# Gate products of three merges moved into the phase before them, and the second weight unit asked first

## The edit

The mixer makes the first two gate products of the merge behind it, in its last round of attention steps: b = 0 ahead of the last value product and b = 1 behind it, into PSUM banks 0 and 1, which the scores no longer need there. `scores_first` for ctx makes the first gate product of merge_routing after its last scores. The merges skip what is made already. In `merge`, the unit of column tile 1 is asked ahead of the two adaLN parts of column tile 0, and no longer behind them; in `merge_routing` it was the first request before.

```diff
+        merged_at = T - S
...
                     if 2 <= i < n + 2:
                         turn(i - 2)
+                    if i == n + 2:
+                        pe.wait_ge(zgd.sem, 64)
+                        pe.wait_ge(eready.sem, n)
+                        self.open_product(l, 0, merged_at, S).then_inc(opened.sem, 1)
                     if i >= 3:
                         values(i - 3)
+                    if i == n + 2:
+                        self.open_product(l, 1, merged_at, S).then_inc(opened.sem, 1)
...
+    def open_product(self, l, b, at, T):
+
+        slot = self.merge_unit(l)[0]
+        for k in range(KD):
+            m = self.nc.tensor.matmul(self.ps[:, b, 0:T], slot(0, b)[:, k, :], self.hT[:, k, at:at + T], start=k == 0, stop=k == KD - 1)
+        return m
+
     def merge(self, l, at, T, ahead, later):
...
             had = (64, 0)
+            OPENED = 2
...
                     if not first:
                         sp.wait_ge(full.sem, (d - 1) * 3)
-                    if not (first and had[s]):
+                    if first and s == 0:
+                        load(sp, 1, 1, w[1])
+                    elif not first:
                         load(sp, d, s, w[s])
                     for q in range(parts):
...
-                        for k in range(KD):
-                            nc.tensor.matmul(ps[:, b, 0:T], slot(s, b)[:, k, :], hT[:, k, at:at + T], start=k == 0, stop=k == KD - 1)
+                        if not (first and s == 0 and b < OPENED):
+                            for k in range(KD):
+                                nc.tensor.matmul(ps[:, b, 0:T], slot(s, b)[:, k, :], hT[:, k, at:at + T], start=k == 0, stop=k == KD - 1)
...
@@ merge_routing
-                        for k in range(KD):
-                            nc.tensor.matmul(ps[:, b, 0:T], slot(s, b)[:, k, :], hT[:, k, 0:T], start=k == 0, stop=k == KD - 1)
+                        if d or b:
+                            for k in range(KD):
+                                nc.tensor.matmul(ps[:, b, 0:T], slot(s, b)[:, k, :], hT[:, k, 0:T], start=k == 0, stop=k == KD - 1)
...
@@ scores_first
+            merged = self.ahead[1] if self.ahead else None
...
                 score(H1 - 1)
+                if merged:
+                    pe.wait_ge(merged.sem, 64)
+                    pe.wait_ge(copied.sem, 5)
+                    self.open_product(l, 0, 0, S).then_inc(opened.sem, 1)
```

More of the change, by code:

```diff
@@ L368, in mixer @@
                  "sfull", "mready", "eready", "pn", "tfull", "tcopied", "ofull", "od",
-                 "rowed", "rowcopied", "colturned", "colcopied", "own", "taps", "msum", "centred", "csqd", "vsum", "croot", "cnormed", "cout")
+                 "rowed", "rowcopied", "colturned", "colcopied", "own", "taps", "msum", "centred", "csqd", "vsum", "croot", "cnormed", "cout",
+                 "opened")
         with self.phase(*names) as (
@@ L376, in mixer @@
                 sfull, mready, eready, pn, tfull, tcopied, ofull, od,
-                rowed, rowcopied, colturned, colcopied, ownd, taps, msum, centred, csqd, vsum, croot, cnormed, cout):
+                rowed, rowcopied, colturned, colcopied, ownd, taps, msum, centred, csqd, vsum, croot, cnormed, cout,
+                opened):
             m_in = (m0, m1, m2)
@@ L1408, in scores_first @@
         with self.phase("loaded", "w1", "full", "copied", "sfull", "first", "rest", "dve_done", "stored0", "stored1",
-                        "m0", "m1", "m2", "m3", "rowed", "rowcopied", "colturned", "colcopied", "affd", "rooted", "scaled", "normed", "shifted", "exped", "keyed",
+                        "m0", "m1", "m2", "m3", "rowed", "rowcopied", "colturned", "colcopied", "affd", "rooted", "scaled", "normed", "shifted", "exped", "keyed", "opened",
                         ahead=ahead) as (
                 block, loaded, w1, full, copied, sfull, first, rest, dd, st0, st1, m0, m1, m2, m3, rowed, rowcopied, colturned, colcopied,
-                affd, rooted, scaled, normed, shifted, exped, keyed):
+                affd, rooted, scaled, normed, shifted, exped, keyed, opened):
+            merged = self.ahead[1] if self.ahead else None
             st, m_in = (st0, st1), (m0, m1, m2, m3)
```

## The program it belongs to

```python
def branch_merge(a_o, zf, zc, zg, lp):
    b, t, _ = zg.shape
    g = jax.nn.sigmoid(zg.astype(jnp.float32)).astype(zg.dtype).reshape(b, t, N_BRANCH, D_MODEL)
    m = (g[:, :, 0] * (a_o @ lp['wb_attn'])
         + g[:, :, 1] * (fourier_mix(zf) @ lp['wb_fnet'])
         + g[:, :, 2] * (conformer_conv(zc, lp) @ lp['wb_conv']))
    return m @ lp['w_out']

def mixer_sublayer(x, ctx, mod_x, mod_c, lp, rope, update_ctx):
    hx = modulate(rmsnorm(x, lp['g_norm1']), sh, sc)
    ...
    cq_x, zf_x, zc_x, zg_x = jnp.split(hx @ lp['w_in'][:, KV_IN:], REST_SPLITS, axis=-1)
    ...
    x = x + gt[:, None, :] * branch_merge(a_x, zf_x, zc_x, zg_x, lp)
```

## Where the time went without the edit

| what | value |
|---|---|
| time, median of 3 | 3972.9 us (3969.48 to 3974.04) |
| profiled execution, its time | 3970.92 us |
| its span | 3969.1 us |
| TensorE matmul busy | 3545.9 us, 89% |
| VectorE busy | 2652.5 us, 67% |
| ScalarE busy | 754.7 us, 19% |
| GpSimd busy | 599.3 us, 15% |
| mean granted TensorE clock | 0.946 |

### One profiled run, no edit

The page is one execution under the profiler, slowest core; times in us unless marked ns, Lnnn a source line. Parts: engine busy times, 40 slices in busy tenths (PEclk is TensorE's granted clock), DMA queues, the critical chain, the costliest instruction groups (busy, mean ns, idle before and its releaser), DMA issues. The chain is left out here.

```text
span 3969.1 us, 42057 instructions
## 1 busy us (share of the span) xinstructions
PE 3545.9 (89%) x14850; PEld 2590.4 (65%) x14850; DVE 2652.5 (67%) x5204; ACT 754.7 (19%) x1998; POOL 599.3 (15%) x521
## 2 busy tenths in 40 slices
PE   8999998799898899998998676765999999999999
PEld 4678887577687778776785232222777676777676
DVE  3654787878888767777548987777683543783543
ACT  3531216400000000005212111101101401101301
POOL 0000000023232222220003444443000000000000
PEclk9999999899999999999999998767999999999999
DMA  4566546799999999992568999999993354783343
GB/s 178 167 175 190 159 127 194 262 396 417 416 397 393 409 416 417 417 409 92 154 198 345 394 422 383 423 422 400 303 320 117 126 172 153 262 301 114 138 159 117
DMA packets 492971, 1096.67 MB, mean 276 GB/s; under 512 B 21700, under 2 KB 347332, under 8 KB 425958
## 3 DMA queue, kind: packets, MB, share of 16 engines
q1 hardware_dynamic: 381640, 503.78, 37.6%
q0 software_dynamic: 73728, 536.90, 32.8%
q10 hardware_dynamic: 37408, 53.48, 3.8%
HBM read 1078.35 MB, written 15.73 MB: 276 GB/s over the span
## 5 line engine op out<-in xcount | busy, mean ns | idle before, releaser
L1821 PE MATMUL ps<-hT,wring 128*128 128x256 f32 x2048 | 486.6, 392 | 66.8 <-DMA wring<-in_v_tab 44.6
L1821 PEld LDWEIGHTS ps<-hT,wring 128*128 128x128 f32 x2048 | 392.8, 195 | 154.2 <-issue 77.0
L1812 PE MATMUL ps<-hT,wring 128*128 128x256 f32 x2048 | 470.2, 383 | 1.5 <-DMA wring<-in_u_first 1.4
L1812 PEld LDWEIGHTS ps<-hT,wring 128*128 128x128 f32 x2048 | 383.1, 190 | 78.0 <-DMA wring<-in_u_first 28.9
L2298 PE MATMUL ps<-pairs,diag 128*128 128x512 f32 x520 | 287.9, 715 | 126.8 <-ACT diag L2394 126.8
L1886 POOL DMA_INDIRECT first_pairs<-in_uv_first_rows,eid x170 | 189.2, 1113 | 1118.9 <-DVE eid L1373 647.1
L2918 PE MATMUL ps<-wring,hff 128*128 128x512 f32 x704 | 309.4, 592 | 1.7 <-ACT hff L3148 1.7
L2298 PEld LDWEIGHTS ps<-pairs,diag 128*128 128x128 f32 x520 | 116.6, 231 | 295.3 <-ACT diag L2394 155.8
L2879 PE MATMUL ps<-wring,hT 128*128 128x256 f32 x1280 | 289.4, 379 | 0.0
L2356 POOL DMA_INDIRECT pairs<-in_uv_second,eid x172 | 205.0, 1192 | 488.7 <-DVE eid L1373 279.6
L2088 DVE CUSTOM_DVE_ANT_0 first_pairs<-first_pairs,htok 128x1024 f32<-128x1024 f32 x170 | 208.2, 1225 | 97.3 <-DMA first_pairs<-in_uv_first_rows,eid 95.2
(11 more groups left out here) (453 smaller groups left out, 5329.2 us busy)
## 6 DMA issues: line engine op xcount, KB each, us to landing
wring<-in_u_first SPq DMA_DIRECT2D x128, 512.0 KB, 14.6
wring<-in_v_tab SPq DMA_DIRECT2D x128, 512.0 KB, 11.2
room<-in_ada_w ACTq DMA_DIRECT2D x32, 1536.0 KB, 8.2
wring<-in_ffn_w_gate SPq DMA_DIRECT2D x44, 1024.0 KB, 5.5
wring<-in_ffn_w_up SPq DMA_DIRECT2D x44, 1024.0 KB, 8.0
wring<-in_ffn_w_down SPq DMA_DIRECT2D x44, 1024.0 KB, 5.0
wring<-in_w_in SPq DMA_DIRECT2D x72, 512.0 KB, 6.6
wring<-in_w_mod SPq DMA_DIRECT2D x32, 1024.0 KB, 5.5
```

Of the source, the lines that this page charges most:

```text
L1812: m = nc.tensor.matmul(ps[:, 4 + e % 2, 0:S], uslot[:, e % 3, k, :], hT[:, k, S:2 * S], start=k == 0, stop=k == KD - 1)
L1821: m = nc.tensor.matmul(ps[:, n // 2, (n % 2) * S:(n % 2 + 1) * S], vslot[:, e % 2, n * P:(n + 1) * P], act_[:, e % 3, :], start=e == 0 and ...
```

## Expected

Bound: TensorE together with what the phase boundary makes it wait for. Terms: -6 us at merge_routing, +1 in each of two plain merges, -4 in all, near 3969 us; predicted 3969.5 us, range 3960 to 3975.

## On the chip

Run time stayed within half a per cent, up by 0.21%.

The changed kernel takes 3983.2 us (median of 9, 3975.75 to 3987.53) against 3973.31 us (median of 9) of the kernel before: ratio 1.0021, 95% interval 1.0013 to 1.003. By that ratio it is slower by about 8 us (the two medians are 9.9 us apart). The profiled execution was the fastest of the nine.

The account below looks back on a forecast made before the run.

Parts of the forecast that it names:

- about 1 lost in each plain merge: Two plain merges behind the mixers: gain gone and next unit asked later, so each about 1 us slower.
- merge_routing wins 6 us: merge_routing: moved product runs at full clock, phase starts about 0.3 us later and lacks 6.2 to 6.6 us; 6 us gained.
- the saving in the plain merges is eaten up by the transfers: Plain merges: first column tile would end some 4.9 us earlier, but later-landing adaLN parts delay VectorE's folding and TensorE's reduction.
- the landing of the merge's first transfers: First merge, asked from 244.5 us on: unit (7.2 us) lands near 252.7, adaLN parts (2.2 us each) near 254.9 and 257.1.
- The reduction was forecast 17.8 us after the start: First merge: TensorE's reduction, at 261.9 us before, waits for VectorE's folding and second gate's multiplication, which ends near 262.3.
- The boundary's delay: End of the mixer: two products of 3.62 us plus last values move the merge's start from 240.7 to near 244.5 us.
- the time would end on the other side: Mixers' tails: products at half clock delay last values and merge's transfers by 3 to 4 us more each; about 3977 us.
- no wait of TensorE in the merge but that at the reduction: First merge: the only TensorE wait forecast there is its reduction waiting for VectorE, which ends near 262.3 us.
- the new order of the requests (the second unit ahead of the parts) takes the gain away: Plain merges: unit asked first, so parts land near 254.9 and 257.1 us, folding ends near 262.3, and the gain is gone.
- the other branch: Plain merges: if the adaLN parts land in time, both merges gain 5 us and the time is 3957 us.

## Afterwards

### Why the prediction was wrong

The prediction was 3969.5 us, a gain of 3 to 4 us: 6 won at merge_routing, about 1 lost in each plain merge. The kernel became 0.21% slower, about 8 us.

The main cause: in the two plain merges the moved products hold back the phase boundary, and behind it there was no time to be won. The first transfers of a merge, two adaLN parts of 0.79 MB and a unit of weights of 2.1 MB, are asked only behind the boundary, since in the program their slots hold work buffers of the mixer to its end. With the requests in the order of before and the products moved, TensorE got to the second column tile's weights 15.85 us after the first request, having waited 8.67 us for them; the kernel before began that tile 16.0 us after its first request, without a wait, and its unit had landed at 15.5. So the 9.4 us of product that were taken out of the merge had run beside transfers that take as long. In the changed kernel the merge starts 5.1 us later against the mixer's last turn (13.5 us, 8.4 before), the reduction comes 21.5 us after the first request (21.2 before), and 2.8 us more are lost behind it, 1.7 of them in a product that takes 5.39 us in place of 3.70 and 0.8 in a wait for the third column tile's weights: 8.2 us in the ctx merge, 6.5 in that of layer 1, less 6.3 at merge_routing.

Point by point:

- That merge_routing wins 6 us was right. With that part alone the kernel ran at a ratio of 0.9983, 6.6 us less. There the product fills a hole that VectorE's routing work leaves open anyway, it runs at full clock (3.62 us where it took 6.57 behind the boundary), and the phase starts no later against the scores.
- That the saving in the plain merges is eaten up by the transfers was right as a mechanism: the wait of VectorE for the first adaLN part (11.35 us) and of the reduction for VectorE (2.64 us) are in the trace. The step that failed is the size of this term, the landing of the merge's first transfers. The prediction took 7.2 us for the unit (2.1 MB at 290 GB/s) and 2.2 us for each part, with about 1 us ahead of them, and so let the unit land 8.2 us and the first part 10.4 us after the start; they landed after 10.8 and 14.2. The reduction was forecast 17.8 us after the start and came after 21.5. This makes 3.7 of the 7.2 us by which the ctx merge came out worse than forecast; the boundary makes 1.3, and what was lost behind the reduction the rest. A rate read in the middle of a stream leaves out the two ends of a transfer: with no product moved into the mixers and the parts not transferred, so that nothing else was asked until the unit had landed, its bytes moved from about 1.0 to 8.6 us after the first request, and it landed at 9.3. The Trainium skill, "DMA: Bandwidth & Descriptors", section "Anatomy of one DMA — SWDGE (gpsimd) path", says of that path that most of a transfer's fixed cost is the confirmation that the last byte has landed. The runs here use another queue, and this one does not show such a split: about 1 us stands ahead of the first byte, and some 0.7 us behind the last.
- The boundary's delay was forecast at 3.8 us and measured 5.1. The prediction ran the moved product at full clock; in the tail of layer 0's mixer, where TensorE was busy 4.56 of the 7.3 us ahead of it, the granted clock over it was 0.71 and it took 5.16 us, not 3.62. The forecast had named this as the way in which the time would end on the other side, with 3 to 4 us more per merge; it was 1.3. The clock does not explain every late boundary: in layer 1 both moved products took 3.72 us, and the request still came 12.5 us after the last turn, where it had come 7.6 us after it.
- The prediction priced no wait of TensorE in the merge but that at the reduction (by its own figures the unit came less than 1 us late for the second tile). A wait costs twice here: behind the 3.62 us at the second tile the granted clock is 0.58, between its two levels of 1.2 and 2.4 GHz, and the product takes 6.35 us; the one behind the reduction's wait takes 5.39. The Trainium skill, "TensorE: Matmul & The Clock Gate", section "HAM oscillation — how this bites in real kernels", tells of matmuls that start at the low clock behind each wait for a transfer; this trace agrees, with 0.58 behind the wait for the unit.
- That the new order of the requests (the second unit ahead of the parts) takes the gain away was wrong as a cause. Asked in the old order, the moved products lost as much, within the intervals (ratio 1.0015, 1.0006 to 1.0024, against 1.0021, 1.0013 to 1.003). With the new order and no products in the mixers the kernel ran at 0.9983, as with the old order. With the products moved, the order decides who waits: in the old order TensorE waits 8.67 us for the second tile's weights and VectorE 3.87 us for a part, in the new one 3.62 us and 11.35 us. Nor was the other branch right, that parts in time would gain 5 us per merge: with no parts transferred the kernel with the moved products ran at 0.9994, no lower than the 0.9984 of the one without them.

What shows it: with the two parts of the first column tile not transferred at all, the kernel with the moved products won back 0.21%, some 8 us, and the kernel without moved products in the plain merges won nothing that the intervals show (0.9984 against 0.9983). One product instead of two, put behind the last values so that the boundary is only about 1 us late, still loses 3.3 us per merge against none: it too waits for the unit, 4.87 us, and then runs slowly.

Open is why the unit needs 10.5 to 10.8 us with the products moved and 9.3 without them, in the new order too. The low DMA rates of the ctx merge, down to 167 GB/s, do not settle it: in the merge of layer 1 it took 10.7 us, and until it landed no slice was under 270 GB/s once the stream ran. No run here freed the unit's slot earlier.

### What to carry to other kernels

In this case work moved ahead of a phase boundary won only where it fitted into idle time that another engine leaves open up to that boundary, as at merge_routing, and where nothing that is asked at the boundary bounds the stretch from which it was taken. So, before moving work, compare two times that run from the boundary: the work that is left, and the landing of the first transfers, request to semaphore. Where they are equal, as in the kernel before (16.0 and 15.5 us), taking work away wins nothing, and every microsecond by which the boundary slips, with what the clock loses in the new wait, is lost.

### What the runs showed of the hardware that was not expected

In the ctx merge of the changed kernel the unit and the first part, 2.9 MB, took 14.2 us to land, with 0.5 us slices down to 167 GB/s; TensorE was busy 7.1 of the first 10.8 us. The unit, four transfers of 512 KB, took 10.5 us from request to use with nothing ahead of it (about 200 GB/s), where the stream in the middle ran at some 290 GB/s, and 9.3 us when, besides, no product was moved into the mixers. The runs do not tell what made the difference.

A product of 16 instructions takes 3.62 us when TensorE has been busy, 4.46 to 5.16 us in the tail of short matmuls of layer 0's mixer (3.72 in that of layer 1), and 5.3 to 6.4 us behind a wait of 3.4 to 8.7 us; the longest wait did not give the slowest product.
